# In three attention stages the vector engine does its side work before it takes the scores of a step, and its top-8 passes one step later

## The chip, the cores and the metric

One core of a Trainium2 chip runs the whole program. The metric is the device time of one execution in microseconds (us); the table below gives the median of three runs.

## The reference, cut to what matters

Two transformer blocks over 512 tokens of width 1024. The first mixes an RWKV recurrence and a dilated window attention, then a mixture of experts. The second has two layers; each has two kinds of attention, "b" (chunked band with a bias) and "a" (sparse, on keys picked by an index score), then gates, a merge and a feed-forward part:

```python
# second block, one layer
score = einsum('bqh,bqhs->bqs', wb, relu(logits)) * INDEX_SCALE     # index score of every key
_, sel = lax.top_k(score, top_k)                                    # top 128 of 512
...
y_a = sparse_indexed_attention(qa, ka, va, qi, ki, wi) @ w_oa
y_b = chunked_band_attention(qb, kb, vb, rel_bias) @ w_ob
merged = sigmoid(ga) * y_a + sigmoid(gb) * y_b
```

## The kernel before, in words

Each engine has its own program, in an order written out by hand, and waits for named marks of other engines. The three attention stages share one class and one schedule: `A1` (first block, 24 units, three per job) and `A2[0]`, `A2[1]` (second block, one per layer, 32 units: 0 to 15 kind "b", 16 to 31 kind "a"). A unit of A2 is a pair of heads and a block of 128 queries; its keys are 1, 2, 3 or 4 chunks of 128, as t mod 4 is 0, 1, 2 or 3. Step t of a stage is, engine by engine:

- TensorE (A2): the gate banks of the step (a bank is half a weight tile against all tokens, 12 matmuls of 512 columns; two banks in even steps and one in odd steps below 16, then one in every even step), the transposes of unit t-2, the products of unit t-3, the sums of a finished head pair, then the scores of unit t+1. The scores of all units of A2 go to the same two banks (0, 1), so scores(t+1) wait for fill(t). In A1 scores(t+1) come first in the step and the units alternate between two pairs of banks.
- VectorE: fill(t) reads the two score banks, adds mask or bias, writes them to SBUF as a..S with their maximum (a..mx, L180), and negates the maximum (a..nm); on every fourth unit of kind "b" the chunk mask is added to the bias first. Then come the things that the loop body of the stage does at the `yield`, and then the closing: copies of transposed weights (a..PT), the division of a finished head pair, oF and oL.
- ScalarE: its part of the loop body (halfH and the copy of a finished gate bank to `stage`), then exp(t), which waits for a..nm, then copies of the transposes (a..PT), and Lr and oH of a finished head pair.

Weights come in f32 and are split in two: ScalarE copies a tile to `halfH`, VectorE writes the rest to `halfL`. In A2 the split runs two tiles ahead of the gate bank in work, into three pairs of buffers; so the halfH of tile m+2 waits until TensorE is done with tile m-1. A split is due in steps 0, 1, 2 mod 4 below step 16, then in steps 16, 20, 24 and 28. In steps 2, 6, 10 and 14 tile m-1 is finished by the first of the two gate banks of that same step.

`top(L, r)` is one of 16 rounds of the top-128 selection: three MAX8 and three MATCH_REPLACE8 over the index scores. `chosen(L)` turns the result into the additive mask `selb`, which the fills from unit 16 on read. In A1 the loop body holds the work of the recurrence's last head pair (`BETWEEN`: norming in steps 1 to 9, gated in 12, turned in 14). The functions that the change edits and the loop around them:

Of the kernel before, what the change touches and what calls it, by code (L numbers as in the profile page):

```python
# [84 lines left out]
class Marks:  # L85
# [12 lines left out]
    def up(self, name, *label, by=1):  # L98
        self.counts[name] = self.counts.get(name, 0) + by
        if label:  # L100
            self.also(name, *label)
        return self.handle(name), by
# [8 lines left out]
    def at(self, *label):  # L111
        if not self.known:
            return None, 0
        name, value = self.known[label]
        return self.handle(name), value

    def now(self, name):
        return self.handle(name), self.counts.get(name, 0)
# [93 lines left out]
def repeat_rows(a, n):  # L212
    return a.unsqueeze(1).to_broadcast([a.shape[0], n, a.shape[1]])
# [21 lines left out]
def program(nc, T, out):  # L235
# [5 lines left out]
    def bank(i):  # L241
        return psum[:, i, :]
# [42 lines left out]
    def K(name, lo=0, hi=None):  # L285
        o, w = CONS[name]
        return con[:, o + lo:o + (w if hi is None else hi)]
# [507 lines left out]
    def beside(L):  # L795

        steps, by_step = list(gate_steps(L)), {}
        for t in range(33):
            n = 2 - t % 2 if t < 16 else 1 - t % 2
            by_step[t] = [x for _ in range(n) if steps for x in steps.pop(0)]  # L800
        assert not steps
        return by_step
# [1027 lines left out]
    def vector_program(ve):  # L1830
        done, beside_ffn = [0], [None]

        def split_to(n, last=LAST_WOVEN):

            while done[0] <= min(n, last):
                m = done[0]
                ve.wait_ge(*at("hsplit", m))
                ve.tensor_tensor(tile_view(halfL[half_of[m]], m), tile_view(ring[ring_of[m]], m),
                                 tile_view(halfH[half_of[m]], m).bitcast(F32), SU).then_inc(*up("split_dve", "lsplit", m))
                done[0] += 1  # L1840
                if beside_ffn[0]:
                    next(beside_ffn[0], None)
# [353 lines left out]
        def attention(A):  # L2196
            D = "at_dve"
            for t in range(A.n + A.lag + 5):
                if t < A.n:
                    n, i = A.units[t]  # L2200
                    job, (lo, hi), s = A.jobs[n], A.span[t], n % A.n_s
                    if t >= A.n_s * A.per:
                        ve.wait_ge(*at(A.tag, "t", t - A.n_s * A.per, 1))
                    if job["key"][0] == "b":
                        for h in range(2):
                            ve.wait_ge(*at(A.tag, "bias", 2 * job["hp"] + h))
                        if job["tb"] == 0:
                            diag = bias[:, 2 * job["hp"] % 4:2 * job["hp"] % 4 + 2, 384:512]
                            ve.tensor_tensor(diag, diag, repeat_rows(K("chunk"), 2), AD).then_inc(*up(D))
                            ve.wait_ge(*now(D))  # L2210
                    ve.wait_ge(*at(A.tag, "s", t))
                    if i:
                        ve.wait_ge(*at(A.tag, "fill", t - 1, 1))
                    for h in range(2):
                        ve.tensor_tensor_reduce(out=A.S[:, s, h, lo:hi], in0=bank(A.score_banks[t % 2][h])[:, 0:hi - lo],
                                                in1=job["pieces"][i][2][h], scale=1.0,
                                                scalar=A.mx[:, s, i - 1, h:h + 1] if i else SENT, op0=AD, op1=MX,
                                                accum_out=A.mx[:, s, i, h:h + 1]).then_inc(*up(D, A.tag, "fill", t, h))
                    if A.last(t):
                        ve.wait_ge(*at(A.tag, "fill", t, 1))  # L2220
                        ve.tensor_scalar(A.nm[:, s, :], A.mx[:, s, i, :], -1.0, None, M).then_inc(*up(D, A.tag, "nm", n))

                yield t
                u = t - A.lag
                if 0 <= u < A.n:
                    n, w = A.units[u][0], A.span[u][1] - A.span[u][0]
                    if A.end(u):
                        l = A.l[:, n % 8 - 3:n % 8 + 1, :]
                        ve.wait_ge(*at(A.tag, "e", n, 1))
                        ve.reciprocal(l, l).then_inc(*up(D, A.tag, "inv", A.jobs[n]["key"]))  # L2230
                    if not A.joint(u) and not A.alone(u):
                        if u >= A.n_p:
                            ve.wait_ge(*at(A.tag, "o", u - A.n_p))
                        ve.wait_ge(*at(A.tag, "t", u, 1))
                        ve.tensor_copy(A.PT[:, u % A.n_p, 1, 0:w],
                                       bank(TURN_BANKS[1])[:, 0:w]).then_inc(*up(D, A.tag, "pt", u, 1))
                job = A.end(u - 2)
                if job:
                    ve.wait_ge(*at(A.tag, "Lr", job["key"]))
                    ve.wait_ge(*now(D))  # L2240
                    ve.tensor_tensor(A.oF, bank(OUT_BANKS[job["acc"]]), A.Lr, M).then_inc(*up(D, A.tag, "oF", job["key"]))
                job = A.end(u - 3)
                if job:
                    ve.wait_ge(*at(A.tag, "oH", job["key"]))
                    ve.tensor_tensor(job["out"][1], A.oF, job["out"][0].bitcast(F32),
                                     SU).then_inc(*up(D, A.tag, "oL", job["key"]))
# [262 lines left out]
        def modulated(L):  # L2509
            D = "side_dve"  # L2510
            for g in range(6):
                ve.wait_ge(*at("mods", g))
            if L:
                ve.wait_ge(*at("f0", "x", 1, 1, 3))
                ve.wait_ge(*at("mod_out", 0))
                ve.wait_ge(*at("mods1"))
            ve.tensor_tensor(mod, bank(GEMM_BANKS[0])[:, 0:48] if L else mods, col(f"bada{L}", 0, 48), AD).then_inc(*up(D, "mod", L))
            ve.wait_ge(*now(D))
            for o, lo, g in ((scm, 8, "gmix"), (scf, 32, "gffn")):
                ve.tensor_scalar(o, mod[:, lo:lo + 8], 1.0, None, AD).then_inc(*up(D))  # L2520
                ve.wait_ge(*now(D))
                ve.tensor_tensor(o, o, col(f"{g}{L}", 0, 8), M).then_inc(*up(D))
            ve.wait_ge(*now(D))
# [68 lines left out]
        def top(L, r):  # L2592

            tag, D = f"p{L}", H_
            for n in range(3):
                acc = sc_[:, n, 0:(n + 2) * 128]
                ve.wait_ge(*at(tag, "replaced", r - 1, n) if r else now(D))
                ve.max(m8[:, n, :], acc).then_inc(*up(D, tag, "max", r, n))
            for n in range(3):
                acc = sc_[:, n, 0:(n + 2) * 128]  # L2600
                ve.wait_ge(*at(tag, "max", r, n))
                ve.match_replace(acc, m8[:, n, :], acc, SENT).then_inc(*up(D, tag, "replaced", r, n))

        def chosen(L):
            D = H_
            ve.wait_ge(*now(D))
            ve.tensor_copy(sel[0], K("chunk")).then_inc(*up(D))
            for n in range(3):
                ve.tensor_scalar(sel[n + 1], sc_[:, n, 0:(n + 2) * 128], -2e38, NEG, ALU.is_gt, M).then_inc(*up(D))
            ve.wait_ge(*now(D))  # L2610
# [90 lines left out]
        for L in range(2):  # L2701
            if L:
                modulated(L)
            norm(f"n3{L}", n3_xn, n3_ht, lambda k: scm[:, k:k + 1], lambda k: mod[:, k:k + 1],
                 G_proj[L][0].tiles[0][0], LAST)
            if L == 0:
                for n in range(2):
                    ve.wait_ge(*at("t2", "sin", n))
            projection(L)
            gates = beside(L)  # L2710
            for t in attention(A2[L]):
                for step, _, c, *x in gates.get(t, []):
                    if step == "gates" and x[1] == 0:
                        split_to(G_gate2[L][c].tiles[x[0]][0] + 2, LAST)
                if t < 16:
                    top(L, t)
                if t == 15:
                    chosen(L)
            merge(f"m2_{L}", LAST)
            norm(f"n4{L}", n4_xn, n4_ht, lambda k: scf[:, k:k + 1], lambda k: mod[:, 24 + k:25 + k],  # L2720
                 G_ffn[L][0][0][0][2][0].tiles[0][0], LAST)
            ffn(L)
# [264 lines left out]
```

## Time and profile before

| | |
|---|---|
| median of three runs | 2968.59 us (2967.39 to 2968.68) |
| profiled execution | 2968.68 us, span 2966.8 us |
| A1, first scores to the last sums | 657 to 746 us |
| A2 of layer 0, first scores to the last sums | 1525 to 1697 us |
| A2 of layer 1, first fill to the last exps | 2335 to 2495 us |
| PE busy | 2800.7 us, 94% |
| DVE busy | 1584.9 us, 53% |
| ACT busy | 900.9 us, 30% |

PE is TensorE's matmuls, DVE VectorE, ACT ScalarE. In a row of the timeline the first number is the start in us from the span's start, the second the duration; a bracket tells how long the engine was idle before and which instruction released it. PEclk 1.00 is TensorE's full clock of 2.4 GHz, 0.50 is 1.2 GHz.

### The profile page before, as it was taken

What the parts mean: (1) busy time and instruction counts of PE and PEld (TensorE: products, weight loads), DVE (VectorE), ACT (ScalarE), POOL (GpSimd) and SP (SyncE); (2) the same over time, 40 slices, a digit from 0 to 9 for tenths busy, and PEclk for the clock granted to TensorE, in tenths of its full rate; (3) what the DMA queues carried; (4) which work ended last, traced back from release to release, by engine and by line L of the source; (5) the groups of instructions that cost most, each with busy time, mean ns of one, the idle gap of its engine ahead of it and who ended that gap; (6) DMA issues with size and microseconds to landing.
All of it is one profiled execution on the core that took longest, in us unless ns stands there. A gap on an engine that the chain in (4) does not pass through costs nothing.

```text
span 2966.8 us, 47334 instructions
## 1 busy us (share of the span) xinstructions
PE 2800.7 (94%) x20508; PEld 2026.3 (68%) x20508; DVE 1584.9 (53%) x2926; ACT 900.9 (30%) x1449; POOL 109.3 (4%) x187
## 2 busy tenths in 40 slices
PE   7999999988969999998999999999989999999999
PEld 5777777865743333336767687888877777778887
DVE  4655565655543333335678457665456774543343
ACT  5313222214410100003345534222233355432231
POOL 0000000000000000000000000000000000000000
PEclk9999999999979999998999999999989999999999
DMA  4223333241379999992234334655322343223332
GB/s 149 80 83 126 101 113 114 77 169 61 128 300 426 427 427 427 427 395 67 83 103 97 116 118 137 195 188 175 96 74 82 102 102 117 93 85 98 95 96 82
DMA packets 148822, 476.87 MB, mean 161 GB/s; under 512 B 12816, under 2 KB 40064, under 8 KB 136192
## 3 DMA queue, kind: packets, MB, share of 16 engines
q1 hardware_dynamic: 114400, 367.62, 34.4%
q0 software_dynamic: 24128, 87.81, 9.1%
q10 hardware_dynamic: 10080, 18.35, 2.2%
q8 instruction: 163, 2.67, 0.4%
q14 instruction: 51, 0.42, 0.1%
HBM read 452.23 MB, written 21.51 MB: 160 GB/s over the span
## 4 chain that ended last, share of the span: by engine, by line
PE 85%; DVE 7%; ACT 3%; DMA 3%; issue 1%; POOL 0%; SPq 0%; ACTq 0%; DVEq 0%; POOLq 0%
PE psum L156 81%; PE psum L159 4%; DVE X L165 1%; DMA kT<-qk_rows 1%; DVE n_ht L168 1%; DVE slot L165 1%; ACT a1S L162 0%; DMA ring<-in_w_rwkv_out 0%; DVE halfL L165 0%; DVE slot L186 0%; ACT halfH L162 0%; DMA Gt<-h_rows,srow 0%; DVE hL L165 0%; DVE a1S L180 0%; ACT slot L162 0%
## 5 line engine op out<-in xcount | busy, mean ns | idle before, releaser
L165 DVE TENSOR_TENSOR halfL<-ring,halfH 128x1024 fp32r<-128x1024 f32 x302 | 367.9, 1220 | 528.5 <-ACT halfH L162 528.0
L162 ACT ACTIVATE halfH<-ring 128x1024 fp32r<-128x1024 f32 x302 | 317.2, 1053 | 742.0 <-PE psum L156 733.4
L156 PE MATMUL psum<-hH,halfH 128*128 128x512 f32 x1200 | 484.7, 404 | 8.6 <-DVE hL L165 5.0
L156 PE MATMUL psum<-hH,halfL 128*128 128x512 f32 x1200 | 470.7, 392 | 0.0
L156 PE MATMUL psum<-hL,halfH 128*128 128x512 f32 x1200 | 470.7, 392 | 0.0
L156 PEld LDWEIGHTS psum<-hH,halfH 128*128 128x128 f32 x1200 | 226.8, 189 | 84.1 <-issue 30.6
L156 PEld LDWEIGHTS psum<-hH,halfL 128*128 128x128 f32 x1200 | 226.9, 189 | 49.0
L156 PEld LDWEIGHTS psum<-hL,halfH 128*128 128x128 f32 x1200 | 227.1, 189 | 43.6 <-issue 0.2
L156 PE MATMUL psum<-wslot,XT 128*64 128x512 f32 x1024 | 248.4, 608 | 0.8 <-DVE XT L165 0.8
L156 PE MATMUL psum<-halfH,hH 128*128 128x512 f32 (+2 forms) x576 | 226.3, 393 | 24.2 <-DVE hL L165 11.7
L156 PE MATMUL psum<-halfL,hH 128*128 128x512 f32 (+2 forms) x576 | 215.1, 373 | 0.0
L156 PE MATMUL psum<-halfH,hL 128*128 128x512 f32 (+2 forms) x576 | 215.0, 373 | 0.0
L165 DVE TENSOR_TENSOR X<-X,psum 128x512 f32<-128x512 f32 x136 | 93.1, 687 | 215.7 <-PE psum L156 212.7
L156 PEld LDWEIGHTS psum<-halfH,hH 128*128 128x128 f32 x576 | 115.7, 201 | 54.4 <-issue 27.8
L156 PEld LDWEIGHTS psum<-wslot,XT 128*64 128x64 f32 x1024 | 64.6, 137 | 127.4 <-issue 126.2
L156 PEld LDWEIGHTS psum<-slot,slot 64*64 64x64 f32 x4096 | 124.6, 135 | 24.4 <-issue 18.1
L156 PE MATMUL psum<-halfH,aH 128*128 128x512 f32 x352 | 136.9, 389 | 0.0
L156 PE MATMUL psum<-halfL,aH 128*128 128x512 f32 x352 | 136.9, 389 | 0.0
L156 PE MATMUL psum<-halfH,aL 128*128 128x512 f32 x352 | 136.9, 389 | 0.0
L156 PE MATMUL psum<-slot,slot 64*64 64x64 f32 x4096 | 133.3, 220 | 3.5 <-DVE slot L165 1.5
L156 PEld LDWEIGHTS psum<-halfH,hL 128*128 128x128 f32 x576 | 116.0, 201 | 17.6
L156 PEld LDWEIGHTS psum<-halfL,hH 128*128 128x128 f32 x576 | 116.2, 202 | 14.6
(456 smaller groups left out, 4135.4 us busy)
## 6 DMA issues: line engine op xcount, KB each, us to landing
wslot<-in_w_gate SPq DMA_DIRECT2D x32, 2048.0 KB, 17.2
wslot<-in_w_up SPq DMA_DIRECT2D x32, 2048.0 KB, 17.3
wslot<-in_w_down SPq DMA_DIRECT2D x32, 2048.0 KB, 18.9
ring<-in_w_in SPq DMA_DIRECT2D x120, 512.0 KB, 3.7
ring<-in_w_gu SPq DMA_DIRECT2D x88, 512.0 KB, 3.5
ada<-in_w_ada POOLq DMA_DIRECT2D x48, 512.0 KB, 4.3
m_in<-in_w_ada POOLq DMA_DIRECT2D x48, 512.0 KB, 4.8
ring<-in_w_down SPq DMA_DIRECT2D x44, 512.0 KB, 3.9
```

The source lines that it names most:

```text
L156: return self.e.matmul(*a, **k)
L159: return self.e.transpose(*a, **k)
L162: return self.e.activation(*a, **k)
L165: return self.e.tensor_tensor(*a, **k)
L168: return self.e.tensor_scalar(*a, **k)
```

## The change

The `yield` of the vector engine's attention loop moves from behind the fill to the head of the step, so that the loop body of step t (weight split, top pass, norming) is issued ahead of fill(t). In A2 the top pass of round t moves to the body of step t+1, and `chosen` to step 16. Other engines keep their programs.

```diff
         def attention(A):
             D = "at_dve"
             for t in range(A.n + A.lag + 5):
+                yield t
                 if t < A.n:
...
                     if A.last(t):
                         ve.wait_ge(*at(A.tag, "fill", t, 1))
                         ve.tensor_scalar(A.nm[:, s, :], A.mx[:, s, i, :], -1.0, None, M).then_inc(*up(D, A.tag, "nm", n))
-
-                yield t
                 u = t - A.lag
...
                 for step, _, c, *x in gates.get(t, []):
                     if step == "gates" and x[1] == 0:
                         split_to(G_gate2[L][c].tiles[x[0]][0] + 2, LAST)
-                if t < 16:
-                    top(L, t)
-                if t == 15:
+                if 1 <= t <= 16:
+                    top(L, t - 1)
+                if t == 16:
                     chosen(L)
```

## Rows read from the trace of the kernel before

**Rows 1.** The page, busy time and share of the span of each engine.
```profile
PE 2800.7 (94%) x20508; PEld 2026.3 (68%) x20508; DVE 1584.9 (53%) x2926; ACT 900.9 (30%) x1449; POOL 109.3 (4%) x187
```

**Rows 2.** Waits of TensorE, 1528 to 1700 us: total, times, longest.
```profile
PE psum L156 <- DVE a20mx L180: 3.1, 4, 1.5
PE psum L159 <- ACT a20PT L162: 2.2, 1, 2.2
```

**Rows 3.** Waits of TensorE in A1, 656 to 746 us.
```profile
PE psum L159 <- ACT a1PT L162: 8.1, 4, 4.0
```

**Rows 4.** Timeline of TensorE: starts of scores 2, 3, 6 to 10, 17, 18.
```profile
1536.14 0.92 PE L156 MATMUL psum<-kbT,qbT 64*128 64x384 f32 x4 [1.50 <-DVE a20mx L180]
...
1542.87 1.13 PE L156 MATMUL psum<-kbT,qbT 64*128 64x512 f32 x4
...
1560.32 0.92 PE L156 MATMUL psum<-kbT,qbT 64*128 64x384 f32 x4
...
1568.94 1.13 PE L156 MATMUL psum<-kbT,qbT 64*128 64x512 f32 x4
...
1573.76 0.49 PE L156 MATMUL psum<-kbT,qbT 64*128 64x128 f32 x4
...
1581.09 0.70 PE L156 MATMUL psum<-kbT,qbT 64*128 64x256 f32 x4
...
1586.36 0.92 PE L156 MATMUL psum<-kbT,qbT 64*128 64x384 f32 x4
...
1630.45 0.70 PE L156 MATMUL psum<-kaT,qaT 64*128 64x256 f32 x4
...
1632.91 0.92 PE L156 MATMUL psum<-kaT,qaT 64*128 64x384 f32 x4
```

**Rows 5.** Timeline of ScalarE: exp, halfH and oH of steps 3, 4, 6, 16.
```profile
1546.99 0.72 ACT L162 ACTIVATE a20S<-a20S,a20nm 128x512 f32<-128x512 f32 x1 [3.37 <-DVE a20nm L168]
...
1548.89 1.05 ACT L162 ACTIVATE halfH<-ring 128x1024 fp32r<-128x1024 f32 x1
...
1564.27 1.06 ACT L162 ACTIVATE halfH<-ring 128x1024 fp32r<-128x1024 f32 x1 [4.01 <-PE psum L156]
...
1629.12 0.40 ACT L162 ACTIVATE a20S<-a20S,a20nm 128x128 f32<-128x128 f32 x1 [1.51 <-DVE a20nm L168]
...
1630.65 0.62 ACT L162 ACTIVATE obH<-a20oF 128x512 fp32r<-128x512 f32 x1
```

**Rows 6.** Timeline of VectorE: top pass, fills, halfL, mask and obL.
```profile
1542.48 1.47 DVE L192 MAX8 m<-sc__234 128x8 f32<-128x256 f32 x3
...
1545.45 0.68 DVE L180 CUSTOM_DVE_ANT_0 a20S<-psum,bias 128x512 f32<-128x512 f32 x1
...
1546.78 0.17 DVE L168 TENSOR_SCALAR a20nm<-a20mx 128x2 f32<-128x2 f32 x1
...
1549.82 0.41 DVE L165 TENSOR_TENSOR bias<-bias,con 128x256 f32<-128x256 f32 x1
...
1550.82 0.17 DVE L168 TENSOR_SCALAR a20nm<-a20mx 128x2 f32<-128x2 f32 x1
...
1555.80 0.43 DVE L180 CUSTOM_DVE_ANT_0 a20S<-psum,bias 128x256 f32<-128x256 f32 x1 [0.72 <-PE psum L156]
...
1565.37 1.23 DVE L165 TENSOR_TENSOR halfL<-ring,halfH 128x1024 fp32r<-128x1024 f32 x1 [2.84 <-ACT halfH L162]
...
1626.85 0.89 DVE L168 TENSOR_SCALAR selb<-sc__234 128x256 f32<-128x256 f32 x3
...
1631.30 0.69 DVE L165 TENSOR_TENSOR obL<-a20oF,obH 128x512 fp32r<-128x512 f32 x1 [1.09 <-ACT obH L162]
```

**Rows 7.** Windows: length, busy PE, PEld, DVE, ACT, POOL, then PEclk, DMA share, GB/s.
```profile
1536.00:1538.00 2.00, 1.86 (x8) 1.19 (x9) 1.98 (x4) 1.57 (x5) 0.00 (x0) 1.00 0.00 0
...
1692.00:1693.00 1.00, 1.00 (x7) 0.69 (x4) 0.35 (x1) 0.62 (x2) 0.00 (x0) 0.50 0.70 262
```

**Rows 8.** Timeline of ScalarE: the square root in step 5 of A1.
```profile
670.98 0.21 ACT L162 ACTIVATE var<-var 128x8 f32<-128x8 f32 x1 [1.67 <-DVE var L168]
```

## The prediction

> **What bounds the kernel now.** I read the page first: TensorE is busy for 94% of the span, VectorE for 53% [rows 1]. By that average VectorE has room, and an edit of its order costs nothing. The change, however, touches three stages only: the first attention (A1, 24 units, 657 to 746 us) and the two of the second block (A2, 32 units each, 1525 to 1697 us and 2335 to about 2505 us). So I read next who TensorE waits for there. In the first A2 stage it waited 3.1 us for VectorE's fills and 2.2 us for a ScalarE copy, in 172 us [rows 2]; in A1 8.1 us for ScalarE, of which one wait is 4.0 us [rows 3]. TensorE sets the pace, and what matters is how long before TensorE needs it each fill is ready.
>
> The third view is the order in time of the three engines in steps 5 to 9 [rows 4 to 6]. The reader is to see three links.
>
> One, A2 has a single pair of score banks, so scores(t+1) on TensorE wait for fill(t) on VectorE, and fill(t) for scores(t). Two, ScalarE takes exp(t-1) and the copies of step t-1 ahead of its half of the split of step t (halfH), and VectorE's half (halfL) waits for that. Three, in steps 2, 6, 10 and 14 the halfH of the step also waits for the first gate bank of the same step (three half buffers): it starts at 1564.27 us after an idle 4.01 us, 3.95 us after scores(6) at 1560.32 [rows 4, 5], and VectorE stands 2.84 us at the halfL [rows 6] with its top pass, whose inputs are ready, behind it. Before the change this idle time is harmless, since fill(6) is already done.
>
> **The change part by part.** Nothing is removed or added; every instruction is issued once. On VectorE the order fill(t), split(t), top(t), closing(t) becomes split(t), top(t-1), fill(t), closing(t). A fill now has other work ahead of it: the wait for halfH, the split and a whole top pass. Behind the waiting halfL are queued the top pass, the fill, the negated maximum for exp(t), hence exp(t) on ScalarE, then ScalarE's next halfH. Before, that loop did not close on itself.
>
> Durations, start to start: halfH to halfL 1.10 (1564.27 to 1565.37 [rows 5, 6]); halfL 1.14 (the row says 1.23; the next starts 0.09 before its end); top pass 2.97 (1542.48 to 1545.45); fill of four chunks 1.33, of one with its bias mask 1.00, of two about 0.81 (two of 0.43 less their overlap), of three 1.07 between them [rows 6]. From the end of a fill to the exp 0.21 (1546.78 to 1546.99); exp of four chunks with the copy behind it 1.90; exp of one with its copies 1.53, and 0.52 more where oH follows (an ACT row of 0.62, overlapped) [rows 5, 6].
>
> Four steps, between scores starts (before: 8.62, 4.82, 7.33, 5.27 [rows 4]):
> - Step 6, scores(6) to scores(7): 3.95 to the halfH, 1.10, 1.14, 2.97, 1.07, and 0.05 for the signal: 10.3 us. Before 8.62. Plus 1.7.
> - Step 7 has no split: top and fill are 4.4 us from scores(7), TensorE needs 4.82. Plus 0; fill(7) is 0.4 early.
> - Step 8, from the end of fill(7): 0.21 + 1.90 + 1.10 + 1.14 + 2.97 + 1.00 = 8.3, so 12.75 after scores(7) with the signal; TensorE's own work is 12.15. Plus 0.6.
> - Step 9, from the end of fill(8): 0.21 + 1.53 + 0.52 + 1.10 + 1.14 + 2.97 + 0.81 = 8.3. Before 5.27. Plus 3.0.
>
> That is 5.3 us per four steps. The stage by it: fill(1) now waits for the halfH of step 1, which comes after exp(0): 0.21 + 0.80 (two of 0.40 [rows 5]) + 1.10, plus 2.1; step 2 is step 6's chain of 10.3 against 6.73 (1536.14 to 1542.87), plus 3.6; step 4 plus 0.6; step 5, with no oH, plus 2.5; steps 6 to 9 and 10 to 13, 10.6; step 14, 1.7. Step 16 has the last top pass and the mask of the selection (1.1, three of them 0.89) ahead of its fill, with no bias mask: from fill(15) 0.21 + 1.90 + 1.10 + 1.14 + 3.0 + 1.1 + 0.55 = 9.0, 13.45 after scores(15). Before: scores(15) start at 1568.94 + 2 x 26.04 = 1621.02 (the pattern of rows 4 repeats), scores(17) at 1630.45, so 9.4. Plus 4.1. In step 17 the exp, copies, oH and obL follow: 0.21 + 2.18 + 0.61 + 0.81 = 3.8 against 2.46 before (1630.45 to 1632.91), plus 1.4. Steps 20, 24 and 28 have a split ahead of the fill and no top pass: the fill slips by some 3 us of which TensorE had 2; I take 0.9 each, from 0 to 2: plus 2.7. The sum is 2.1 + 3.6 + 0.6 + 2.5 + 10.6 + 1.7 + 5.5 + 2.7 = 29 us per layer, 58 for both. The second layer runs the same loop. Steps of the second half otherwise keep their order, except that the copies and divisions closing a step now come ahead of the top pass; they wait for ScalarE or TensorE anyway. No DMA moves: the engine queues of SP, POOL and ScalarE are untouched, and only follow.
>
> In A1 the edit puts nine norming passes (steps 1 to 9), gated (12) and turned (14) ahead of the fill of their step. Two effects of one size: the square root of step 5, which ScalarE awaited 1.67 us [rows 8] ahead of the exp on which the 4.0 us stall hangs, gets its input a fill earlier, minus 1.1 (two score passes of three chunks, some 0.55 each); other exps get their maximum later by one pass of about 0.6 (the 512-wide pass of rows 6 is 0.69), and in step 14 the fill waits for yH, together plus 1 to 3. I take plus 1, and minus 1 to plus 4 as its bounds.
>
> The clock. After the idle 2.2 us in the last steps of A2 the granted clock is 0.50, which is 1.2 GHz; after the 1.5 us wait at 1536.14 it stays 1.00, 2.4 GHz [rows 2, 4, 7]. The new stalls are 3.5, 3.6, 2.5, 3, 3 and 4 us a layer. After those of steps 1, 5, 9 and 13 the chain runs through TensorE's scores and first gate bank, so half a clock there for some 3 us costs up to 1.5 to 2; behind the others it is mostly hidden by the top pass. The bounds are 0 and 10 us a layer; I take 4, since the new stalls are nearer in length to the one that was followed by half clock, and not every one need be. Plus 8. The Trainium skill (TensorE: Matmul & The Clock Gate, section on HAM oscillation) says that a kernel with repeated idle gaps pays the return to the half clock at each one. By that rule the sum would be 12 to 20 us on top instead of 8; by the row at 1536 it would be nothing.
>
> 58 + 8 + 1 = 67 us. The profiled execution took 2968.68 us (span 2966.8, 1.9 around it), 0.1 above the median of the three: 2968.7 + 67 = 3036.
>
> **Rivals.**
> - The slack takes it (chance 0.05). TensorE's share of 94% and its few waits speak for it: the fill of step 6 was done 6 us ahead of its scores. Then the time is 2968 plus or minus 3. Against it, the chain of step 6 alone is 10.3 us in a step of 8.62, and VectorE cannot take the top pass first, as the 2.84 us idle shows.
> - Faster (0.03). The early square root in A1 shortens the 4.0 us stall, and with it the stretch of half clock behind it: at most 4.0 plus 2.5, so 2962. It decides only if A2 adds under 6.5 us, that is, if halfH and halfL come about 4.5 us earlier per four steps than I have them. ScalarE would have to take the halfH ahead of the exp, and its order says otherwise.
> - The waits shrink (0.07): ScalarE, itself delayed, keeps a halfH ready, so that only the step 2, 6, 10, 14 waits and step 16 count: 2 x (3.6 + 5.1 + 5.5) = 28, so 2997. Against it: the exp of the step before is ahead of each halfH in ScalarE's order.
> - Every stall brings the half clock, and A1 loses its 4 (part of my case, its upper end): 58 + 20 + 4 gives 3051.
>
> **How the numbers follow.** My case has 0.85: 3036, its own range 3012 (three quarters of the 58 and no clock) to 3056 (10% more than the 58, with clock and A1 at their upper bounds). The range adds 2 us at either end, 3010 to 3058; the rivals, 0.15 together, are left out of it. A difference under 0.2% (5.9 us) is about what a measurement of this kernel cannot tell from none. Faster 0.03, same 0.05, slower 0.92.
>
> **What would show it.** In the changed kernel's profile: TensorE's wait for VectorE's fills in each A2 stage grows from 3.1 to about 30 us; the wait is longest, 3 to 4 us, in front of scores 2, 3, 10, 14 and 17; VectorE's idle time in front of halfL grows and shifts in front of the fill; the distance of scores(6) to scores(10) is 31 to 32 us instead of 26.04; granted clock dips inside 1530 to 1660. A1 is as long as before within 4 us. VectorE's busy time is unchanged. I am wrong if ScalarE's halfH is early in steps 1 mod 4, or if fills still end before TensorE's gate banks do.

## The result: slower, 3044.9 us, and the profile after

The changed kernel takes 3044.89 us (median of four, 3041.87 to 3047.17) against 2968.64 before: 76 us or 2.5% more, ratio 1.0252 with a 95% interval of 1.0236 to 1.0267. Its profiled execution has a span of 3044.8 us against 2966.8.

First the page of the changed kernel, busy time of each engine, which answers to [rows 1]:

```profile
PE 2824.5 (93%) x20508; PEld 2037.3 (67%) x20508; DVE 1586.8 (52%) x2926; ACT 898.4 (30%) x1449; POOL 109.2 (4%) x187
```

VectorE does the same 2926 instructions in 1586.8 us (1584.9 before); no work was added. TensorE has the same 20508 matmuls but 24 us more busy time: some of them ran slower (the clock, below). Neither number says where 76 us went; the stages do. Each length is read from the profiled execution, from the first fill to the last sums of the stage, in us:

| stage | before | after | difference |
|---|---|---|---|
| A1 | 86.2 | 84.7 | -1.5 |
| A2, layer 0 | 166.6 | 206.5 | +39.9 |
| A2, layer 1 | 166.8 | 206.3 | +39.5 |
| all the rest | 2547.2 | 2547.3 | +0.1 |

So the loss is in the two A2 stages, in equal parts. The next view is TensorE's waits in the changed kernel, 1528 to 1740 us, then 2365 to 2580 us (total, times, longest), beside [rows 2]:

```profile
PE psum L156 <- DVE a20mx L180: 26.0, 16, 3.9
PE psum L159 <- ACT a20PT L162: 4.5, 5, 2.2
```

```profile
PE psum L156 <- DVE a21mx L180: 26.0, 16, 3.9
PE psum L159 <- ACT a21PT L162: 4.5, 5, 2.2
```

The wait for fills went from 3.1 us in 4 waits to 26.0 in 16. VectorE, which is in front of it, stood idle in its turn. Its waits below step 16 in the changed kernel, 1528 to 1656 us:

```profile
DVE halfL L165 <- ACT halfH L162: 41.0, 11, 8.0
DVE obL L165 <- ACT obH L162: 4.4, 2, 2.2
```

and in the kernel before, 1528 to 1624 us:

```profile
DVE halfL L165 <- ACT halfH L162: 8.5, 3, 2.8
```

This is the reading that the page's 52% hides: VectorE is not short of time in this stage, it spends 41 us waiting at the head of its queue, with the top pass and the fill behind it.

The chain itself, in the changed kernel. Scores 2, 3, 4 and 6 to 10, 14 and 17 on TensorE (compare [rows 4]):

```profile
1537.88 1.65 PE L156 MATMUL psum<-kbT,qbT 64*128 64x384 f32 x4 [3.41 <-DVE a20mx L180]
...
1551.20 2.08 PE L156 MATMUL psum<-kbT,qbT 64*128 64x512 f32 x4 [3.50 <-DVE a20mx L180]
...
1557.61 0.49 PE L156 MATMUL psum<-kbT,qbT 64*128 64x128 f32 x4
...
1571.87 0.92 PE L156 MATMUL psum<-kbT,qbT 64*128 64x384 f32 x4 [1.58 <-DVE a20mx L180]
...
1582.25 1.13 PE L156 MATMUL psum<-kbT,qbT 64*128 64x512 f32 x4 [1.64 <-DVE a20mx L180]
...
1587.08 0.49 PE L156 MATMUL psum<-kbT,qbT 64*128 64x128 f32 x4
...
1595.03 0.70 PE L156 MATMUL psum<-kbT,qbT 64*128 64x256 f32 x4 [0.46 <-DVE a20mx L180]
...
1603.28 1.65 PE L156 MATMUL psum<-kbT,qbT 64*128 64x384 f32 x4 [2.91 <-DVE a20mx L180]
...
1637.26 1.65 PE L156 MATMUL psum<-kbT,qbT 64*128 64x384 f32 x4 [2.92 <-DVE a20mx L180]
...
1663.81 1.23 PE L156 MATMUL psum<-kaT,qaT 64*128 64x256 f32 x4 [3.90 <-DVE a20mx L180]
```

and ScalarE and VectorE in step 5 of the same kernel, ahead of scores(6):

```profile
1564.24 0.40 ACT L162 ACTIVATE a20S<-a20S,a20nm 128x128 f32<-128x128 f32 x1 [2.53 <-DVE a20nm L168]
...
1565.77 1.05 ACT L162 ACTIVATE halfH<-ring 128x1024 fp32r<-128x1024 f32 x1
```

```profile
1564.03 0.17 DVE L168 TENSOR_SCALAR a20nm<-a20mx 128x2 f32<-128x2 f32 x1
1566.85 1.23 DVE L165 TENSOR_TENSOR halfL<-ring,halfH 128x1024 fp32r<-128x1024 f32 x1 [2.65 <-ACT halfH L162]
1567.99 1.48 DVE L192 MAX8 m<-sc__234 128x8 f32<-128x256 f32 x3
...
1570.95 0.42 DVE L180 CUSTOM_DVE_ANT_0 a20S<-psum,bias 128x256 f32<-128x256 f32 x1
```

The loop can be read off these lines: fill(4) is complete at 1564.03, where its maximum is negated; exp(4) starts 0.21 later; halfH of step 5 behind it at 1565.77; halfL at 1566.85, after VectorE stood 2.65 us; the top pass; and only then fill(5) at 1570.95, which TensorE had awaited.

### The profile page after: what moved, and what is told of

Read it like the earlier page. It is cut to its first block, busy times and chain, and to the rows that moved or that the text cites. A ratio compares the mean times of both kernels' runs of the same rounds, so it can differ in the third digit from the quotient of the medians.

```text
span 3044.8 us, 47336 instructions
## 1 busy us (share of the span) xinstructions
PE 2824.5 (93%) x20508; PEld 2037.3 (67%) x20508; DVE 1586.8 (52%) x2926; ACT 898.4 (30%) x1449; POOL 109.2 (4%) x187
## 4 chain that ended last, share of the span: by engine, by line
PE 78%; DVE 12%; ACT 5%; DMA 2%; issue 2%; POOL 0%; DVEq 0%; ACTq 0%; SPq 0%; POOLq 0%
PE psum L156 75%; PE psum L159 3%; DVE halfL L165 2%; DVE sc__234 L195 2%; DVE m L192 1%; ACT halfH L162 1%; DVE X L165 1%; DMA kT<-qk_rows 1%; DVE a20S L180 1%; DVE a21S L180 1%; DVE n_ht L168 1%; ACT a1S L162 1%; DVE slot L165 0%; DVE slot L186 0%; ACT a21S L162 0%
## 5 line engine op out<-in xcount | busy, mean ns | idle before, releaser
L156 PE MATMUL psum<-hH,halfH 128*128 128x512 f32 x1200 | 492.0, 410 | 9.0 <-DVE hL L165 5.3
L156 PEld LDWEIGHTS psum<-halfH,hH 128*128 128x128 f32 x576 | 115.0, 200 | 56.3 <-issue 29.5
```

What stands on the lines that cost most here:

```text
L156: return self.e.matmul(*a, **k)
```

## The experiments

All were timed against the kernel before on the same chip; where only A2 is changed, A1 keeps its fill-first order. In the edits, the stage's loop yields twice, as "head" ahead of the fill and as "middle" behind it, and each body names its place.

### Only one stage: a2_only and a1_only

```diff
-        for n in attention(A1):
+        for place, n in attention(A1):
+            if place != "middle":      # a2_only; "head" in a1_only
+                continue
```

In a1_only the A2 body stays at "middle", as before.

> Only the two A2 stages have the new order; A1 keeps its fill ahead of the norming. My theory (in A2 each fill stands behind halfH, halfL and a top pass): the whole loss is here, so 76 to 78 us slower than before, about 3045 us, with 39 to 40 us more in each A2 stage. Rival (A1 has part of the loss, or gives back time): the loss differs from 76 by more than 5 us.

> Only A1 has the new order. My theory: A1 gets about 1.4 us shorter, as in the changed kernel's profile, and the experts' stage behind it, which waits for its weights, takes this back: within 3 us of before, 2966 to 2971 us. Rival (the early square root gives more): 4 to 7 us faster.

Measured: a2_only 3043.34 us, ratio 1.0250 (1.0231 to 1.0269); a1_only 2967.47 us, ratio 0.9994 (0.9984 to 1.0003). All of the loss is in A2: 74 us by the medians, 2 less than expected, with 39.7 us in the first A2 stage of its profile and 34.1 in the second, where 39 to 40 had been expected for each (the clock, below, has the reason for the difference). A1 gives no difference that can be measured. Its stage took 83.1 to 86.3 us in the six profiled executions with the new order (84.7 in a1_only) and 84.0 to 86.4 in the six with the old one, so the 1.5 us of the table is not clear of its own spread.

### One half of the edit at a time: split_first and top_first

```diff
                 if place == "head":
                     (split of the step)
                 if place == "middle":
                     top(L, t)          # split_first; chosen at 15
```

```diff
                 if place == "head":
                     top(L, t - 1)      # top_first, 1 <= t <= 16; chosen at 16
                 if place == "middle":
                     (split of the step)
```

> A2 alone, and only the weight split moves ahead of the fill; the top pass stays behind the fill of its own step. If the loss comes from the split's wait for ScalarE alone, 50 us or more of the 76 stay. By my durations the fill finds TensorE's slack large enough for the split without a top pass between them, except in steps 1, 16, 17, 20, 24 and 28: 5 us a layer, so about 10 us slower than before, 2974 to 2984 us.

> A2 alone, and only the top pass moves ahead of the fill (one step later than before, as in the change); the split stays behind the fill. If the loss comes from the top pass in front of the fill, 20 us or more. By my durations the top pass runs while TensorE is still at the gate banks and costs nothing: within 4 us of before, 2965 to 2973 us.

Measured: split_first 2978.63 us, ratio 1.0034 (1.0024 to 1.0045); top_first 2969.96 us, ratio 0.9999 (0.9988 to 1.0009). Each half lies where the durations put it, and the two do not add up: about 10 us and 0 us apart, 74 together. The slack of a fill swallows the top pass whole and the split nearly; it does not swallow the split with a top pass behind it. VectorE in step 6 of split_first shows it:

```profile
1566.24 1.23 DVE L165 TENSOR_TENSOR halfL<-ring,halfH 128x1024 fp32r<-128x1024 f32 x1 [4.09 <-ACT halfH L162]
1567.38 0.55 DVE L180 CUSTOM_DVE_ANT_0 a20S<-psum,bias 128x384 f32<-128x384 f32 x1
```

The wait for halfH is longer than in the kernel before (4.09 us against 2.84 [rows 6]), but the fill comes straight behind the halfL.

### The same work ahead of the fill, in the other order: top_split_fill

```diff
                 if place == "head":
                     top(L, t - 1)
                     (split of the step)
```

> A2 alone, and all of the split and the top pass ahead of the fill as in the change, but the top pass first, in the time in which VectorE waits for halfH. The same work stands ahead of each fill, in the other order. If the amount of work ahead of the fill is what costs, 70 us slower than before as in the change. By my theory the top pass hides in the wait: 6.6 us a layer without the clock, so 13 to 20 us slower than before, 2982 to 2989 us.

Measured: 2984.57 us, ratio 1.0055 (1.0037 to 1.0072), 16 us slower than before, against 72 us for the changed kernel on the same chip (which has A1 changed too, worth nothing by a1_only). It is not the amount of work ahead of the fill that costs, but a top pass that queues behind the wait for halfH instead of filling it. VectorE in step 6 of this kernel:

```profile
1562.25 0.67 DVE L195 MATCH_REPLACE8 sc__234<-m,sc__234 128x512 f32<-128x512 f32 x1
1567.06 1.23 DVE L165 TENSOR_TENSOR halfL<-ring,halfH 128x1024 fp32r<-128x1024 f32 x1 [4.14 <-ACT halfH L162]
1568.20 0.55 DVE L180 CUSTOM_DVE_ANT_0 a20S<-psum,bias 128x384 f32<-128x384 f32 x1
```

### The wait on ScalarE: act_early

```diff
                 for step, *x in gates.get(t, []):
                     (gate_tile if step == "gates" else gate_kept)(*x)
+                if (t + 1) % 4 < 2 and t < 16:
+                    for step, *x in gates.get(t + 1, []):
+                        if step == "gates":
+                            gate_tile(*x)
```

on top of the changed kernel.

> The changed kernel, but in A2 ScalarE makes the halfH of steps 0 and 1 mod 4 (up to step 16) already in the step before, ahead of that step's exp. If the loop exp, halfH, halfL, top, fill, exp carries the loss of these steps, the waits for fills 0 and 1 mod 4 shrink, and by my durations 8 to 10 us a layer go without the clock, 10 to 13 with it: 3019 to 3029 us. Rival (the halfH of steps 2 mod 4 carries it all): no gain over the changed kernel.

Measured: 3025.02 us, ratio 1.0196 (1.0179 to 1.0214); the changed kernel again on the same chip (after_again) took 3039.91, so 15 us less; the slowest of the four executions, 3027.5, is well below the fastest of after_again, 3037.9. The A2 stages took 197.7 and 193.9 us against 203.7 and 200.7, 6 to 7 us less each, where 8 to 10 had been expected. TensorE's wait in the first A2 stage:

```profile
PE psum L156 <- DVE a20mx L180: 19.8, 14, 3.5
```

instead of 26.1 us in after_again. The exp in front of the halfH is part of the loop. What stays is of two kinds. The waits of steps 2 mod 4, ahead of scores 3, 7, 11 and 15, have TensorE's own gate bank in them, and are 8.4 us together. The waits ahead of scores 2, 10, 14 and 17 are 9.2 us. Ahead of scores(10) the halfH of step 9, now in front of exp(8), itself stands 3.46 us for a gate bank, with that exp and the head pair's oH (obH) behind it on ScalarE, and VectorE stands at obL instead of at halfL:

```profile
1587.98 1.06 ACT L162 ACTIVATE halfH<-ring 128x1024 fp32r<-128x1024 f32 x1 [3.46 <-PE psum L156]
```

```profile
1591.10 0.69 DVE L165 TENSOR_TENSOR obL<-a20oF,obH 128x512 fp32r<-128x512 f32 x1 [3.66 <-ACT obH L162]
```

The edit takes one link out of the loop and lengthens another.

### The clock: after_again, filler2 and filler3

> The changed kernel once more, for comparison on the same chip with the three below: 3040 to 3048 us.

Measured: 3039.91 us, ratio 1.0248 (1.0229 to 1.0266), 0.1 us below the range expected.

```diff
+        FILLER = {1: 24, 2: 24, 5: 8, 6: 8, 9: 20, 10: 8, 13: 20, 14: 8, 16: 26}   # filler2
+        FILLER = {1: 14, 2: 14, 5: 6, 6: 6, 9: 12, 10: 6, 13: 12, 14: 6, 16: 16}   # filler3
...
                 if A.per == 1 and t + 1 < A.n:
+                    if t in FILLER:
+                        b = OUT_BANKS[1 - (t - 3) // 4 % 2]
+                        clear(b)
+                        for _ in range(FILLER[t]):
+                            pe.matmul(bank(b)[:, 0:128], ident, ident, start=True, stop=True)
                     scores(t + 1)
```

> The changed kernel, with 146 small matmuls per layer (128 columns, identity times identity, into an output bank that is not in use and is overwritten later) put on TensorE ahead of the scores for which it stands idle in A2: 24, 24, 8, 8, 20, 8, 20, 8 and 26 of them ahead of scores 2, 3, 6, 7, 10, 11, 14, 15 and 17. They do no work of the kernel. If the half clock after the idle times costs 10 us a layer, as I read the 39.7 us against my 29, the granted clock stays at 1.00 in A2 and the kernel is 15 to 20 us faster than the changed one, about 3026 us. Rival (the clock costs nothing on the path and my chain was 10 us a layer too short): no gain, or a few us slower, 3043 to 3055 us.

Measured: 3037.96 us, ratio 1.0240 (1.0223 to 1.0257). This missed its expectation. The reason is in TensorE's timeline of that run:

```profile
1532.05 5.52 PE L156 MATMUL psum<-con 128*128 128x128 f32 x48
1537.49 0.92 PE L156 MATMUL psum<-kbT,qbT 64*128 64x384 f32 x4
```

24 fillers took 5.5 us where 3.4 had been idle, so they pushed the scores back themselves: the clock stayed at 1.00 from 1528 to 1656 us, but the stages took 202.9 and 203.3 us. With fewer of them:

> The filler experiment again with fewer small matmuls: one of them took 0.23 us in the run before, so that the first set outlasted the idle times (5.5 us ahead of scores 2 and 3, where the changed kernel stood 3.4 and 3.5). Now 14, 14, 6, 6, 12, 6, 12, 6 and 16 of them, 3.2, 1.4, 2.7 and 3.6 us, just under the idle times. They do no work of the kernel. If the half clock costs about 10 us a layer, the clock stays at 1.00, each A2 stage is 9 to 11 us shorter than in the changed kernel and the whole 17 to 22 us, a ratio to before of about 1.018. Rival (the clock costs nothing on the path): the ratio stays at 1.024 to 1.025.

Measured: 3021.62 us, ratio 1.0186 (1.0171 to 1.0202), 18 us less than the changed kernel by the ratios to before (1.0248 and 1.0186; the two ran on different chips). The granted clock (the number 1.00 or 0.9x near the end of a row), 1528 to 1656 us and the rest of the stage, first in the changed kernel, then in filler3:

```profile
1528.00:1656.00 128.00, 107.89 (x581) 78.88 (x580) 79.59 (x238) 45.52 (x109) 4.09 (x7) 0.91 0.37 87
1656.00:1740.00 84.00, 73.08 (x540) 53.26 (x539) 38.18 (x122) 42.51 (x109) 3.15 (x5) 0.94 0.27 92
```

```profile
1528.00:1656.00 128.00, 123.32 (x800) 96.75 (x799) 86.86 (x261) 49.77 (x121) 3.94 (x6) 1.00 0.35 83
1656.00:1730.00 74.00, 67.07 (x506) 49.23 (x505) 31.16 (x95) 41.32 (x98) 5.12 (x8) 0.98 0.32 109
```

A mean of 0.91 over 128 us is 23 us at the half clock (2 x 0.09 x 128). With the fillers the clock is 1.00 and 0.98 (the kernel before has 1.00 up to 1656 us and 0.98 in the second half of the stage) and the A2 stages take 196.1 and 196.2 us, 29.5 and 29.4 more than before: what is left is the bare chain. The 10 us above that in the changed kernel's stages are the clock. They are not a fixed price: the stages of after_again took 203.7 and 200.7 us, and those of a2_only 206.3 and 200.9, so that it cost 4 to 10 us a stage. The five longest waits of a stage are of much the same length in these three executions (2.9 to 3.9 us); what differs is whether, and when, the half clock follows. Two waits of after_again, ahead of scores(14) of each layer:

```profile
1636.29 0.92 PE L156 MATMUL psum<-kbT,qbT 64*128 64x384 f32 x4 [2.90 <-DVE a20mx L180]
...
2475.36 0.92 PE L156 MATMUL psum<-kbT,qbT 64*128 64x384 f32 x4 [2.92 <-DVE a21mx L180]
```

and the granted clock behind each:

```profile
1638.00:1641.00 3.00, 3.00 (x9) 2.35 (x8) 0.00 (x0) 0.44 (x1) 0.00 (x0) 0.50 0.00 0
...
2475.00:2485.00 10.00, 8.72 (x62) 6.76 (x62) 5.05 (x15) 3.12 (x7) 0.00 (x0) 1.00 0.20 57
```

Both scores ran at the fast duration (0.92 us), but behind the first the clock fell within two microseconds, and behind the second it did not fall. The duration of the scores alone does not tell whether a stall was followed by the half clock.

### A version that could beat both: top_from_1

```diff
             for t in attention(A2[L]):
+                if t == 6:
+                    top(L, 5)
...
-                if t < 16:
-                    top(L, t)
+                if 0 < t < 16:
+                    top(L, t - (t < 6))
```

> The kernel before with one edit: no top pass in step 0 of A2, so that fill(1) and scores(2) are not behind it, and two in step 6, one of them ahead of the split, where VectorE stands idle for 2.84 us. The wait of 1.5 us ahead of scores(2) goes: 1.5 us a layer, 3 us in all, 0.1%. If other waits take its place, nothing. A ratio of 0.998 to 1.000 to before.

Measured: 2965.72 us, ratio 0.9993 (0.9983 to 1.0003). The two A2 stages were 1.4 and 2.5 us shorter (165.2 and 164.3 us), but the whole is not told apart from before. Nothing here beats the old order by more than a measurement can tell.

## Why the prediction came out

Forecast 3036 us in 3010 to 3058, slower by 67; measured slower by 76. The mechanism held, and the term of the clock was too small.

- Steps of the chain, in the profiled execution: scores(6) to (7) 10.38 us (I had 10.3), (7) to (8) 4.83 (4.82), (8) to (9) 7.95 (7.33 + 0.6), (9) to (10) 8.25 (8.3); the four together 31.4 against 26.04 before [rows 4]. Scores(15) to scores(17) took 13.4 us (13.45), and a round of four steps in the second half of the stage 1.0 to 1.2 us more than before (0.9).
- The chain's sum: 58 us for both layers; with the clock held up, 29.5 + 29.4 = 59.
- Steps 4 and 5 were off in the changed kernel: plus 0.6 and 2.5 forecast, plus 0.0 and 1.6 measured. Steps 2 and 3 ran at the half clock there (scores(2) to (3) 13.3 us against the 10.3 of the chain, (3) to (4) 6.4 against the 4.83 of scores(7) to (8)), and while TensorE was slow VectorE gained on it: fill(3) was done 2.1 us ahead of scores(4), where the chain has 0.4 for fill(7). In filler3, with the full clock, the two steps were plus 0.5 and 2.5. So a part of what the clock took in step 3 came back in steps 4 and 5; the chain and the clock are not independent terms, as the sum has them.
- The clock: plus 8 forecast (4 a layer, bounds 0 and 10). This is the mis-sized term. Against the stages of filler3 it cost 20 us for both layers in the profiled execution of the changed kernel, about the upper bound, but 12 in that of after_again and 15 in that of a2_only, and 18 by the ratios of after_again and filler3. I had taken a value below the middle because not every stall need bring the half clock. In the profiled execution every wait of 2.9 us and more did: the scores 2, 3, 10, 14 and 17 behind them ran at the slow duration (1.65 us for 384 keys where 0.92 is the fast one, 2.08 for 512 against 1.13, 1.23 for 256 against 0.70), and the clock stayed at 1.00 behind the waits of 1.6 us ahead of scores 6 and 7. In the two stages of after_again nine of the ten waits of 2.88 to 3.90 us were followed by the half clock, three of them only after the scores had run at the fast duration, and one of 2.92 us was not.
- The Trainium skill (TensorE: Matmul & The Clock Gate, section on HAM oscillation) says that a kernel with repeated idle gaps pays the return to the half clock at each. The profiled execution agrees for its waits of 2.9 us and more; after_again does so for nine of ten.
- A1: plus 1 with bounds of minus 1 and plus 4 forecast; minus 1.5 in the stage, within its spread, and nothing in the total. No run separates the early square root from the late fills.
- The rivals: the slack takes the top pass, and all but about 10 us of the split, as top_first and split_first show, but not both in the order of the change. The faster case fell, since a1_only is not faster. The case in which the waits of the other steps vanish (2997) fell as well: those waits are there in the changed kernel, and in act_early, where ScalarE's halfH is issued a step earlier for two of every three splits, 3025 is left, and VectorE waits for obH in its place.
- What I said would show: the wait for fills of about 30 us was 26.0; the longest waits of 3 to 4 us stand ahead of the five scores named; VectorE's busy time is unchanged.

## What to carry to other kernels

An instruction that waits at the head of an in-order queue delays everything behind it, so the question about an early issue is not how long the work is, but what it waits for and what then stands behind it; 10 us for the split and nothing for the top pass became 74 for both with the split in front, and 16 with the top pass in front. Work that needs nothing belongs ahead of a wait, not behind it. And when several stalls of TensorE of some 3 us come in a row, price each as the stall plus the slow matmuls behind it, and take that as an upper value: a stall is not always followed by the half clock, and the engine behind which TensorE waits gains while TensorE is slow.

## What the runs showed of the hardware that was not expected

The half clock made the changed kernel's own time uneven: the A2 stage of layer 1 took 206.3 and 200.7 us in two executions of one program, with 5 stalls of 2.9 us and more in each, while with fillers in the stalls the two stages of one execution took 196.1 and 196.2. Fillers of 0.23 us each, 92 a stage, which do no work, made the kernel 18 us faster than the one that stood idle; with 146 a stage the gain was gone. From start to start a small f32 matmul of 128 columns costs 0.23 us on TensorE (24 of them, two records each, in 5.5 us), twice the 0.11 us of a transpose of the same shape (eight of them, one record each, in 1.03 us).
